# Pairs of tokens per expert gather, and gathers issued between the two halves of a top 16

## The chip, the cores and the metric

The kernel runs on the 8 cores of one Trainium2 chip. Each core computes 32 of the 256 frames (with the earlier frames that it needs) and nothing is exchanged between cores. The metric is the device time of the slowest core, in microseconds (us).

## What is computed

Two layers, each a token mixer and then a PEER channel mixer; at the end a final norm. The change is in PEER alone:

```python
q = (ht @ wq).reshape(T, 8, 2, 128)                # 8 heads
s = einsum("thpk,hpnk->thpn", q, keys)             # 128 keys for each half of a query
sv, si = top_k(s, 16)
cand = sv[:, :, 0, :, None] + sv[:, :, 1, None, :] # 16 x 16 sums
cv, ci = top_k(cand.reshape(T, 8, 256), 16)
expert = i1 * 128 + i2                             # 16 experts per head: 128 picks per token
gw = softmax(cv)                                   # over the 16 picks of one head
act = gelu(einsum("thkd,td->thk", u_tab[expert], ht))
out = einsum("thk,thkd->td", gw * act, v_tab[expert])
```

An expert's row of u (1024 float32) and its row of v lie one behind the other, 8 KB together. A token needs 128 of them, 1.05 MB.

## The kernel before

**The two streams of data.** SyncE loads 124 chunks of weights, 1 MB each, into `ring`, which has 14 slots. It waits before a load only until the work on the chunk 14 places back is done (L336 in the profile's names) and once, ahead of the 9th chunk from the first projection chunk of layer 1 on, until all but two tokens of layer 0 are through PEER (`v_mm`, L335). GpSimd issues the expert gathers (L398): `gather` has 5 buffers (`GBUF`) of 128 partitions x 2048, one gather fills one of them, and from the sixth on a gather waits for the `v` product of the one five places back. Both streams run on the same 16 DMA engines.

**Tokens and layers.** Layer 0 has PEER for 62 tokens on a grid of 64 slots, layer 1 for 32 on 32. So there are 94 gathers. In the top 16 a partition holds a token slot and a group of heads: 2 groups with 4 heads each in layer 0, 4 groups with 2 heads each in layer 1, and the heads of a group are done in two halves, `for half in range(2)`.

**The top 16 of one half** (VectorE): `top16` on the scores in PSUM (L718 to L730), the candidates (L753), `top16` on these, `shifted` (L759) for ScalarE's exponential (L524), the look-up of the keys (L770, L774, L777), `expert` (L779) and `pick_idx` (L783). TensorE then turns `pick_idx` (L975), so that the picks lie along the partitions: the first half of the heads on partitions 0 to 63, the second on 64 to 127, one column per token. VectorE casts the result into `idx` (`take_idx`, L746). Before this, `take_idx(0)` stands behind the first `top16` of half 1, and `take_idx(1)` behind the softmax of all heads (L789 to L793). `pick_w` (L799) is turned into `gate_w` (L987, L808) once for all heads. ScalarE waits for `gate_w` before its first `select`. On TensorE the transposes that make `h_rows` (L982) stand behind the turn of half 0's picks.

**Early gathers.** In layer 0 no gather is issued before both halves are there. In layer 1 the first four tokens (`EARLY`) are gathered in two pieces: the lower 64 partitions when half 0's indices are there, the upper 64, through `idx_upper`, when half 1's are. The scratch of `top16` lies in a gather buffer that is not used by these.

**The loop over tokens.** For each: ScalarE writes `sel` (L532), TensorE broadcasts the token's row of `h_rows` to all partitions (L998), VectorE takes the 128 dot products with u (L816), ScalarE applies gelu and multiplies by the gate into column 63 of a zeroed `wz` (L544, L549), TensorE adds the weighted v rows into the token's row of PSUM (L1016). Between tokens VectorE does the `ada` steps (L577, L580) for the next layer's modulation vectors, and TensorE sums them (L863). The last gather of layer 1 is cut into two column halves, so that its u part lands first.

Of the kernel before, what the change touches and what calls it, by code (L numbers as in the profile page):

```python
# [20 lines left out]
U32 = mybir.dt.uint32  # L21
# [4 lines left out]
P = 128  # L26
D = 1024
# [67 lines left out]
def build(nc, x, vectors, mask_in, inv_in, weights, experts, out):  # L95
    ctx = ExitStack()
    with ctx:
        def sb(name, shape, dt=F32):
            return ctx.enter_context(nc.sbuf_tensor(name, shape, dt))
# [33 lines left out]
        gate_w = sb("gate_w", [P, 64])  # L133
        idx = sb("idx", [P, 64], U32)

        idx_upper = sb("idx_upper", [64, 64], U32)
# [27 lines left out]
        flat = gather[:, :, :].rearrange("p b n -> p (b n)")  # L164
        at = [0]
# [14 lines left out]
        PICK_BANK, GATE_BANK = MEAN_BANK, 1  # L180
# [111 lines left out]
        EARLY = (0, GBUF - 1)  # L292
        SPARE = [(BEFORE[l] + EARLY[l]) % GBUF if EARLY[l] else 0 for l in range(DEPTH)]
        early_tokens = [BEFORE[l] + i for l in range(DEPTH) for i in range(EARLY[l])]

        def gathers_done(n):

            return 16 * (n // GBUF + 1 + sum(e <= n and e % GBUF == n % GBUF for e in early_tokens))
# [43 lines left out]
        def _(pool):  # L342
# [9 lines left out]
            for l in range(DEPTH):  # L352
                for g in range(GROUPS[l]):
                    pool.memset(group_mask[g * SLOTS[l]:(g + 1) * SLOTS[l], l, g:g + 1], 1.0)
                pool.drain()
            pool.affine_select(out=ident[:, :], in_=ident[:, :], compare_op=ALU.not_equal, fill=1.0,
# [3 lines left out]
            for l in range(DEPTH):  # L360
# [35 lines left out]
                def gather_token(i, rows, places):  # L396
                    n, m = BEFORE[l] + i, FIRST[l] + i
                    pool.indirect_dma_start(  # L398
                        gather[rows, n % GBUF, :], None, experts[l][:, :],
                        bass.IndirectOffsetOnAxis(ap=places[:, m:m + 1], axis=0)).then_inc(gather_full[n % GBUF], 16)  # L400
# [7 lines left out]
                whole = TOKENS[l] - (l == DEPTH - 1)  # L408
                for i in range(EARLY[l], TOKENS[l]):
# [4 lines left out]
                    if i < whole:  # L414
                        gather_token(i, slice(0, P), idx)
                        continue

                    singles = experts[l].rearrange("e (b n) -> (e b) n", b=2)
                    pool.wait_ge(idx_single_ready, 1)
                    for b, full in enumerate((gather_full[n % GBUF], last_v_full)):  # L420
                        pool.indirect_dma_start(
                            gather[:, n % GBUF, b * D:(b + 1) * D], None, singles,
                            bass.IndirectOffsetOnAxis(ap=idx_single[:, b:b + 1], axis=0)).then_inc(full, 16)

        @block.scalar
        def _(act):
# [19 lines left out]
            for l in range(DEPTH):  # L446
# [76 lines left out]
                act.wait_ge(logits_ready, 2 * (l + 1))  # L523
                act.activation(expo[:, 0:s], shifted[:, 0:s], ACT.Exp).then_inc(expo_ready, 1)  # L524


                def select(i):
                    n, m = BEFORE[l] + i, FIRST[l] + i
                    if n >= 2:

                        act.wait_ge(bc_mm, n - 1)
                    act.activation(sel[:, n % 2, :], ident2[:, m:m + 1].broadcast_to([P, P]),  # L532
                                   ACT.Copy).then_inc(sel_ready, 1)
# [3 lines left out]
                act.wait_ge(gate_w_ready, l + 1)  # L537
                select(0)
                for i in range(TOKENS[l]):
                    n, m = BEFORE[l] + i, FIRST[l] + i  # L540
# [3 lines left out]
                    act.activation(acts[:, m:m + 1], dots[:, m:m + 1], ACT.Gelu)  # L544
# [4 lines left out]
                    act.activation(wz[:, n % NWZ, 63:64], acts[:, m:m + 1], ACT.Copy,  # L549
                                   scale=gate_w[:, m:m + 1]).then_inc(wz_ready, 1)  # L550
# [6 lines left out]
        def _(dve):  # L557
# [59 lines left out]
            for l in range(DEPTH):  # L617
# [98 lines left out]
                def top16(values, spare, width, count, best, where):  # L716
# [19 lines left out]
                sizes = (u_n * NKEYS, hg * TOPK * TOPK, hg * TOPK * TOPK, u_n * TOPK * TOPK, u_n * TOPK * TOPK)  # L736
                work, cand, cand2, one_hot, picked = (
                    flat[:, SPARE[l] * CHUNK + sum(sizes[:i]):SPARE[l] * CHUNK + sum(sizes[:i + 1])] for i in range(5))

                def take_idx(half):  # L740

                    dve.wait_ge(picks_mm, 2 * l + half + 1)
                    rows = slice(half * 64, half * 64 + 64)
                    if half == 1 and EARLY[l]:
                        dve.tensor_copy(idx_upper[:, 0:s], ps[0:64, PICK_BANK, 64:64 + s])
                    dve.tensor_copy(idx[rows, 0:s], ps[rows, PICK_BANK, 0:s]).then_inc(idx_ready, 1)  # L746
                for half in range(2):
                    dve.wait_ge(score_mm, 2 * l + half + 1)
                    top16(ps[:, SCORE_BANK + half, :], work, NKEYS, u_n, top_v, top_i)
                    if half == 1:  # L750
                        take_idx(0)
# [12 lines left out]
                    for a, (n, op) in enumerate(((4, ALU.logical_shift_right), (TOPK - 1, ALU.bitwise_and))):  # L764
# [22 lines left out]
                dve.wait_ge(expo_ready, l + 1)  # L787
                by_head = expo[:, 0:s].rearrange("p (h k) -> p h k", k=TOPK)
                dve.tensor_reduce(total[:, 0:2 * hg], by_head, axis=AX.X, op=ALU.add)  # L789
                dve.drain()  # L790
                dve.reciprocal(total_r[:, 0:2 * hg], total[:, 0:2 * hg])
                dve.drain()
                dve.tensor_tensor(shares[:, 0:s].rearrange("p (h k) -> p h k", k=TOPK), by_head,  # L793
                                  total_r[:, 0:2 * hg].unsqueeze(2).broadcast_to([P, 2 * hg, TOPK]), ALU.mult)
                take_idx(1)
                dve.drain()
                for half in range(2):
                    here = shares[:, half * n_pick:(half + 1) * n_pick]
                    last = dve.tensor_tensor(pick_w[:, half, :].rearrange("p (g n) -> p g n", g=GROUPS[l]),  # L799
                                             here.unsqueeze(1).broadcast_to(by_group), groups, ALU.mult)  # L800
                last.then_inc(pick_w_ready, 1)
                if l == DEPTH - 1:
                    for b in range(2):
                        last = dve.tensor_scalar(idx_single[:, b:b + 1], ps[:, PICK_BANK, s - 1:s], 2.0, float(b),
                                                 ALU.mult, ALU.add)
                    last.then_inc(idx_single_ready, 1)
                dve.wait_ge(gate_mm, l + 1)
                dve.tensor_copy(gate_w[:, 0:s], ps[:, GATE_BANK, 0:s]).then_inc(gate_w_ready, 1)  # L808


                for i in range(TOKENS[l]):
                    n, col = BEFORE[l] + i, FIRST[l] + i
# [7 lines left out]
                        accum_out=dots[:, col:col + 1]).then_inc(dot_ready, 1)  # L820
# [25 lines left out]
        def _(pe):  # L846
# [54 lines left out]
            for l in range(DEPTH):  # L901
# [68 lines left out]
                def turn_picks(half):  # L970
                    pe.wait_ge(picks_ready, 2 * l + half + 1)
                    if half == 1 and EARLY[l]:
                        pe.matmul(ps[0:64, PICK_BANK, 64:64 + s], pick_idx[:, half, :], token_ident[:, 0:s], start=True,
                                  stop=True)
                    pe.matmul(ps[half * 64:half * 64 + 64, PICK_BANK, 0:s], pick_idx[:, half, :], token_ident[:, 0:s],  # L975
                              start=True, stop=True).then_inc(picks_mm, 1)
                pe.wait_ge(ident4_ready, 1)
                turn_picks(0)

                pe.wait_ge(h_lo_ready, l + 1)  # L980
                for k in range(KD):
# [3 lines left out]
                turn_picks(1)  # L985
                pe.wait_ge(pick_w_ready, l + 1)
                pe.matmul(ps[:, GATE_BANK, 0:s], pick_w[:, :, :].rearrange("p h n -> p (h n)"), token_ident[:, 0:s],  # L987
                          start=True, stop=True).then_inc(gate_mm, 1)
# [14 lines left out]
                for i in range(TOKENS[l]):  # L1003
                    n, col = BEFORE[l] + i, FIRST[l] + i
# [92 lines left out]
```

## Time and profile before

| | us |
|---|---|
| median of three timed runs | 711.45 |
| lowest, highest | 711.36, 713.34 |
| span of the profiled execution, slowest core (core 1) | 720.0 |
| spans of the eight cores in that execution | 713.6 to 720.0 |
| busy: TensorE, VectorE, ScalarE, GpSimd | 440.3, 382.1, 132.9, 126.5 |
| DMA, mean over the span | 320 GB/s, 230.08 MB |

The page gives the profiled execution's span and no other time of it. The span is from the first to the last instruction. A core's DMA share is the mean busy share of its 16 DMA engines. All times below are from the start of core 1's span, if no other core is named.

### The profile page before, as it was taken

How to read it: one execution, taken by the hardware profiler on the slowest of the kernel's cores; microseconds unless marked ns; L12 is line 12 of the kernel's file. 1: busy time of each engine (PE TensorE's matmuls, PEld its weight loads, DVE VectorE, ACT ScalarE, POOL GpSimd, SP SyncE). 2: the span in 40 equal slices, each digit the busy share in tenths (PEclk: the TensorE clock that was granted, in tenths of full speed). 3: DMA queues.
4: the chain of work that ended last, by engine and by line, in shares of the span. 5: the costliest groups of instructions: out<-in, count | busy, mean ns of one | idle time of the engine just before them, and what ended most of it. 6: DMA issues, size and time to landing. Idle time of an engine off the chain costs nothing.

```text
span 720.0 us, 5898 instructions; the slowest of 8 cores (713.6 to 720.0 us)
## 1 busy us (share of the span) xinstructions
PE 440.3 (61%) x1880; PEld 176.3 (24%) x1880; DVE 382.1 (53%) x665; ACT 132.9 (18%) x436; POOL 126.5 (18%) x149
## 2 busy tenths in 40 slices
PE   0179994656721455856575666775985543566765
PEld 0133332323311111313121221232333222123221
DVE  3745997363394255554535555755381236474434
ACT  3001125002101111111111111223144101122222
POOL 1000033000002131212222222420012004233230
PEclk9998896668965595777578675977897685557555
DMA  8999999999999999999999999996999998999993
GB/s 255 329 337 335 327 329 326 333 339 332 336 327 335 327 336 333 332 330 337 333 337 336 326 339 335 314 337 212 330 337 346 338 331 239 277 326 337 333 334 147
DMA packets 32350, 230.08 MB, mean 320 GB/s; under 512 B 3776, under 2 KB 4032, under 8 KB 4544
## 3 DMA queue, kind: packets, MB, share of 16 engines
q1 hardware_dynamic: 18576, 131.14, 54.2%
q0 software_dynamic: 13744, 98.57, 42.2%
q8 instruction: 15, 0.25, 0.2%
q14 instruction: 15, 0.12, 0.1%
HBM read 229.56 MB, written 0.13 MB: 319 GB/s over the span
## 4 chain that ended last, share of the span: by engine, by line
DMA 53%; PE 23%; DVE 13%; issue 4%; ACT 3%; DVEq 2%; POOL 1%; SPq 0%; ACTq 0%; POOLq 0%
DMA gather<-in_experts,idx 36%; DMA ring<-in_weights 17%; PE ps L883 14%; PE ps L1016 4%; DVE product L816 3%; DVE ada_acc L580 3%; PE ps L863 2%; PE ps L898 1%; PE ps L998 1%; POOL gather L398 1%; DVEq L579 1%; ACT wz L549 1%; DVE gather L723 1%; ACT acts L544 1%; DVE gather L770 1%
## 5 line engine op out<-in xcount | busy, mean ns | idle before, releaser
L1016 PE MATMUL ps<-gather,wz 128*32 128x256 f32 (+1 forms) x504 | 129.5, 735 | 134.9 <-ACT wz L549 132.0
L816 DVE SCALAR_TENSOR_TENSOR product<-gather,ps 128x1024 f32<-128x1024 f32 x94 | 114.8, 1222 | 179.4 <-DMA gather<-in_experts,idx 157.5
L883 PE MATMUL ps<-ring,gather 128*32 128x256 f32 (+2 forms) x768 | 157.2, 581 | 35.5 <-DMA ring<-in_weights 23.2
L398 POOL DMA_INDIRECT gather<-in_experts,idx x93 | 95.7, 1030 | 412.0 <-PE ps L1016 245.8
L580 DVE SCALAR_TENSOR_TENSOR ada_acc<-ring,c_act,ada_acc 128x1024 f32<-128x1024 f32 x84 | 108.0, 1286 | 10.4 <-DMA ring<-in_weights 3.5
L998 PE MATMUL ps<-h_rows,sel 128*128 128x512 f32 x188 | 97.2, 613 | 1.5 <-ACT sel L532 0.8
L883 PEld LDWEIGHTS ps<-ring,gather 128*32 128x32 f32 (+2 forms) x768 | 54.3, 148 | 125.2 <-issue 98.8
L544 ACT ACTIVATE acts<-dots 128x1 f32<-128x1 f32 x94 | 19.2, 204 | 295.5 <-DVE product L816 292.0
L1016 PEld LDWEIGHTS ps<-gather,wz 128*32 128x32 f32 (+1 forms) x504 | 21.8, 154 | 187.5 <-ACT wz L549 181.9
L998 PEld LDWEIGHTS ps<-h_rows,sel 128*128 128x128 f32 x188 | 40.8, 269 | 100.1 <-issue 66.6
L863 PE MATMUL ps<-ones,ada_acc 128*128 128x1 f32 x192 | 34.4, 309 | 33.6 <-DVE ada_acc L580 33.6
L470 ACT ACTIVATE rows_sb<-ps 128x512 f32<-128x512 f32 (+2 forms) x22 | 12.7, 578 | 179.4 <-PE ps L883 175.4
L863 PEld LDWEIGHTS ps<-ones,ada_acc 128*128 128x128 f32 x192 | 35.6, 280 | 35.3 <-DVE ada_acc L580 34.1
L653 DVE TENSOR_TENSOR product<-gather,vecs 128x992 f32<-128x992 f32 x24 | 30.4, 1306 | 1.0
L532 ACT ACTIVATE sel<-ident 128x128 fp32r<-128x128 f32 x94 | 27.5, 294 | 12.6 <-DVE gate_w L808 12.6
L549 ACT ACTIVATE wz<-acts,gate_w 128x1 f32<-128x1 f32 x94 | 27.9, 297 | 6.5
L656 DVE TENSOR_REDUCE gather<-product 128x32 f32<-128x992 f32 x24 | 27.4, 1181 | 0.9
L366 POOL TENSOR_TENSOR gather<-gather,mask 128x376 f32<-128x376 f32 (+1 forms) x4 | 3.2, 800 | 122.2 <-ACT gather L477 122.2
L853 PE MATMUL ps<-red,mean_w 128*128 128x64 f32 (+2 forms) x18 | 5.5, 399 | 29.4 <-DVE red L607 29.4
L898 PE MATMUL ps<-ident,rows_sb 128*128 128x128 f32 (+1 forms) x84 | 14.7, 301 | 6.4 <-ACT rows_sb L470 4.8
L718 DVE MAX8 top_v<-ps 128x8 f32<-128x128 f32 x12 | 2.8, 286 | 28.6 <-PE ps L956 28.6
L975 PE MATMUL ps<-ident,pick_idx 128*64 128x64 f32 (+1 forms) x8 | 1.7, 316 | 24.5 <-DVE pick_idx L783 24.5
(110 smaller groups left out, 232.7 us busy)
## 6 DMA issues: line engine op xcount, KB each, us to landing
ring<-in_weights SPq DMA_DIRECT2D x124, 1024.0 KB, 33.2
gather<-in_experts,idx POOLq DMA_INDIRECT x93
vecs<-in_vectors SPq DMA_DIRECT2D x1, 400.0 KB, 3.8
x_t<-in_x SPq DMA_DIRECT2D x1, 376.0 KB, 4.4
inv<-in_inv SPq DMA_DIRECT2D x1, 128.0 KB, 6.3
out_x<-gather SPq DMA_DIRECT2D x1, 128.0 KB, 1.7
gather<-in_experts,idx_upper POOLq DMA_INDIRECT x4
mask<-in_mask SPq DMA_DIRECT2D x1, 47.0 KB, 5.0
```

Source lines behind the costliest of these rows:

```text
L398: pool.indirect_dma_start(gather[rows, n % GBUF, :], None, experts[l][:, :], bass.IndirectOffsetOnAxis(ap=places[:, m:m + 1], axis=0)).the ...
L532: act.activation(sel[:, n % 2, :], ident2[:, m:m + 1].broadcast_to([P, P]), ACT.Copy).then_inc(sel_ready, 1)
L544: act.activation(acts[:, m:m + 1], dots[:, m:m + 1], ACT.Gelu)
L549: act.activation(wz[:, n % NWZ, 63:64], acts[:, m:m + 1], ACT.Copy, scale=gate_w[:, m:m + 1]).then_inc(wz_ready, 1)
L580: last = dve.scalar_tensor_tensor(acc, w, c_act[:, k:k + 1], acc, ALU.mult, ALU.add)
L653: dve.tensor_tensor(taps[b], windows, w.unsqueeze(1).broadcast_to([P, CONV_T, TAPS]), ALU.mult)
L656: dve.tensor_reduce(conv[:, j, t:t + CONV_T], taps[b], axis=AX.X, op=ALU.add)
L816: dve.scalar_tensor_tensor(product[:, 0, :].rearrange("p (b n) -> p b n", b=2), gather[:, n % GBUF, 0:D].rearrange("p (b n) -> p b n", b=2 ...
L863: last = pe.matmul(ps[:, ADA_BANK, v * KD + j:v * KD + j + 1], ada_acc[:, a % 2, j * P:(j + 1) * P], ones[:, 0:1], start=True, stop=True)
L883: last = pe.matmul(ps[part * count:(part + 1) * count, bank, 0:width], src[:, k, at_:at_ + count], ring[:, slot, w:w + width], start=(k == 0),
L998: last = pe.matmul(ps[:, CAST_BANK + 2 * (n % 2) + half, :], sel[:, n % 2, :], h_rows[:, half * 512:(half + 1) * 512], start=True, stop=True)
L1016: last = pe.matmul(ps[q * s:(q + 1) * s, V_BANK, 0:width], wz[:, n % NWZ, 63 - col:63 - col + s], gather[:, n % GBUF, D + q * width:D + (q ...
```

## The change

One gather no longer brings 128 picks of one token, but the 64 picks of half of the heads for two tokens, still on all 128 partitions: partitions 0 to 63 for the even token of the pair, 64 to 127 for the odd one. The number of gathers stays 94. The slots of half 0 for all pairs come first, then those of half 1. GpSimd issues half 0's gathers as soon as half 0's indices are there, up to the five buffers. `EARLY` and `idx_upper` are gone. The softmax, its turn and the indices are made for each half. `sel` picks two tokens, `wz` has two columns (63 and 64) with `gate_w` as the input and the activations as the scale. The scratch of `top16` in half 1 lies in `rows_sb`. `take_gate(0)` stands where `take_idx(0)` stood. ScalarE's first `select` no longer waits for `gate_w`. The transposes for `h_rows` stand ahead of the turn of half 0's picks.

```diff
+        PAIRS = [t // 2 for t in TOKENS]
+        def slot_of(l, i):
+            half, pair = divmod(i, PAIRS[l])
+            return half, pair, FIRST[l] + 2 * pair
...
-                pool.wait_ge(idx_ready, 2 * l + 1)
-                for i in range(EARLY[l]):
-                    gather_token(i, slice(0, 64), idx[0:64])
-                pool.wait_ge(idx_ready, 2 * l + 2)
-                for i in range(EARLY[l]):
-                    gather_token(i, slice(64, P), idx_upper)
+                for i in range(TOKENS[l]):
+                    half, pair, _ = slot_of(l, i)
+                    if pair == 0:
+                        pool.wait_ge(idx_ready, 2 * l + half + 1)
                     if n >= GBUF:
                         pool.wait_ge(v_mm, n - GBUF + 1)
+                    if l < DEPTH - 1 or n < last_slot:
+                        pool.indirect_dma_start(
+                            gather[:, n % GBUF, :], None, experts[l][:, :],
+                            bass.IndirectOffsetOnAxis(ap=idx[:, half, pair:pair + 1],
+                                                      axis=0)).then_inc(gather_full[n % GBUF], 16)
...
-                act.wait_ge(gate_w_ready, l + 1)
                 select(0)
...
+                    if pair == 0:
+                        act.wait_ge(gate_w_ready, 2 * l + half + 1)
+                    act.activation(wz[:, n % NWZ, 63:65], gate_w[:, half, pair, :], ACT.Copy,
+                                   scale=acts[:, i:i + 1]).then_inc(wz_ready, 1)
...
+                    dve.wait_ge(expo_ready, 2 * l + half + 1)
+                    dve.tensor_reduce(total[:, 0:hg], by_head, axis=AX.X, op=ALU.add)
+                    dve.reciprocal(total_r[:, 0:hg], total[:, 0:hg])
+                    take_idx(half)
+                    dve.tensor_tensor(shares[:, here]...)
+                    dve.tensor_tensor(pick_w[:, half, :]...).then_inc(pick_w_ready, 1)
+                take_gate(1)
...
+                    for a in range(2):
+                        last = pe.matmul(ps[a * 64:(a + 1) * 64, PICK_BANK, half * 32:half * 32 + PAIRS[l]],
+                                         pick_idx[:, half, :], token_ident[:, first:first + 2 * PAIRS[l] - 1:2], ...)
+                for half in range(2):
+                    turn_picks(half)
+                    turn_gates(half)
```

## Rows read from the trace of the kernel before

**Rows 1.** The page: head, and DMA in 40 slices of 18 us
```profile
span 720.0 us, 5898 instructions; the slowest of 8 cores (713.6 to 720.0 us)
...
DMA  8999999999999999999999999996999998999993
GB/s 255 329 337 335 327 329 326 333 339 332 336 327 335 327 336 333 332 330 337 333 337 336 326 339 335 314 337 212 330 337 346 338 331 239 277 326 337 333 334 147
```

**Rows 2.** Stages: stretch, length, busy per engine (count), PEclk, DMA share, GB/s
```profile
208.00:484.00 276.00, 160.76 (x453) 58.03 (x451) 146.09 (x233) 44.56 (x182) 65.49 (x62) 0.70 0.99 332
486.00:494.00 8.00, 7.03 (x22) 1.91 (x22) 3.69 (x6) 1.70 (x7) 0.00 (x0) 0.84 0.30 101
494.00:600.00 106.00, 68.87 (x578) 30.73 (x576) 47.19 (x124) 27.52 (x72) 8.81 (x17) 0.77 0.99 334
600.00:602.00 2.00, 0.00 (x0) 0.00 (x0) 1.78 (x7) 0.02 (x1) 1.73 (x2) 0.50 0.37 57
602.00:622.00 20.00, 7.35 (x30) 3.37 (x30) 8.93 (x28) 3.55 (x11) 7.98 (x10) 0.50 1.01 212
622.00:708.00 86.00, 59.91 (x295) 21.60 (x294) 43.05 (x64) 19.48 (x84) 25.99 (x27) 0.58 0.99 336
```

**Rows 3.** Timeline of GpSimd, layer 1: start, us, what [idle before]
```profile
599.94 0.94 POOL L398 DMA_INDIRECT gather<-in_experts,idx  x1 [54.38 <-DVE idx L746]
...
607.49 0.95 POOL L398 DMA_INDIRECT gather<-in_experts,idx_upper  x1 [3.11 <-DVE idx L746]
...
612.20 0.95 POOL L398 DMA_INDIRECT gather<-in_experts,idx  x1 [0.27 <-issue]
618.88 0.94 POOL L398 DMA_INDIRECT gather<-in_experts,idx  x1 [5.73 <-PE ps L1016]
```

**Rows 4.** Waits of SyncE's weight stream: us in total, times, longest
```profile
SPq L336 <- DVE ada_acc L580: 227.3, 29, 50.3
...
SPq L335 <- PE ps L1016: 61.7, 1, 61.7
```

**Rows 5.** Timeline of GpSimd, layer 0
```profile
224.58 1.11 POOL L398 DMA_INDIRECT gather<-in_experts,idx  x1 [107.66 <-DVE idx L746]
...
240.61 0.94 POOL L398 DMA_INDIRECT gather<-in_experts,idx  x1 [10.09 <-PE ps L1016]
```

**Rows 6.** Timeline of VectorE, layer 0: end of half 0
```profile
206.74 0.23 DVE L783 TENSOR_TENSOR pick_idx<-expert,group_mask 128x64 f32<-128x64 f32 x1
```

**Rows 7.** Timeline of VectorE, layer 1: half 0's end, half 1's end, first slots
```profile
596.30 0.23 DVE L783 TENSOR_TENSOR pick_idx<-expert,group_mask 128x64 f32<-128x64 f32 x1
...
606.07 0.23 DVE L783 TENSOR_TENSOR pick_idx<-expert,group_mask 128x64 f32<-128x64 f32 x1
606.21 0.18 DVE L789 TENSOR_REDUCE total<-expo 128x2 f32<-128x32 f32 x1
...
607.03 0.19 DVE L746 CAST idx<-ps 64x32 uint32<-64x32 f32 x1
607.31 0.36 DVE L799 TENSOR_TENSOR pick_w<-shares,group_mask 128x64 f32<-128x64 f32 x2
...
608.40 0.19 DVE L808 COPY gate_w<-ps 128x32 f32<-128x32 f32 x1 [0.47 <-PE ps L987]
615.61 1.22 DVE L816 SCALAR_TENSOR_TENSOR product<-gather,ps 128x1024 f32<-128x1024 f32 x1 [7.01 <-DMA gather<-in_experts,idx_upper]
...
618.12 1.22 DVE L816 SCALAR_TENSOR_TENSOR product<-gather,ps 128x1024 f32<-128x1024 f32 x1 [1.28 <-DMA gather<-in_experts,idx_upper]
```

**Rows 8.** Timeline of TensorE, layer 1: last scores, transposes for h_rows
```profile
592.48 0.67 PE L956 MATMUL ps<-ring,q_t 128*32 128x128 f32 x16 [0.60 <-ACTq L519]
...
596.99 1.97 PE L982 MATMUL ps<-ident,h_parts 128*128 128x128 f32 x8
```

**Rows 9.** Timeline of ScalarE, layer 1
```profile
599.00 1.02 ACT L521 ACTIVATE h_rows<-ps 128x1024 fp32r<-128x1024 f32 x1 [6.70 <-PE ps L982]
```

**Rows 10.** Windows of core 1: the seam between the layers
```profile
470.00:505.00 35.00, 23.19 (x74) 9.65 (x76) 17.27 (x33) 9.83 (x29) 3.51 (x4) 0.77 0.84 271
```

**Rows 11.** Windows of core 2: the seam, then layer 1's top 16
```profile
470.00:505.00 35.00, 21.48 (x78) 8.27 (x80) 16.71 (x31) 9.32 (x28) 4.00 (x4) 0.77 0.99 339
585.00:640.00 55.00, 29.37 (x148) 11.53 (x140) 35.57 (x90) 10.78 (x37) 18.47 (x18) 0.50 0.96 286
```

**Rows 12.** Windows of core 3: layer 1's top 16
```profile
585.00:640.00 55.00, 26.48 (x154) 10.86 (x150) 34.88 (x104) 10.08 (x34) 16.30 (x17) 0.56 0.93 268
```

More of the change, by code:

```diff
@@ L132, in build @@
         acts = sb("acts", [P, 64])
[L133 to L136 removed]
+        gate_w = sb("gate_w", [P, 2, 32, 2])
+        side = sb("side", [P, 2])
+        idx = sb("idx", [P, 2, 32], U32)
         idx_single = sb("idx_single", [P, 2], U32)
@@ L289, in build @@
         HG = [HEADS // 2 // g for g in GROUPS]
-        EARLY = (0, GBUF - 1)
-        SPARE = [(BEFORE[l] + EARLY[l]) % GBUF if EARLY[l] else 0 for l in range(DEPTH)]
-        early_tokens = [BEFORE[l] + i for l in range(DEPTH) for i in range(EARLY[l])]
+        PAIRS = [t // 2 for t in TOKENS]
+        def slot_of(l, i):
+            half, pair = divmod(i, PAIRS[l])
+            return half, pair, FIRST[l] + 2 * pair
         def gathers_done(n):
-            return 16 * (n // GBUF + 1 + sum(e <= n and e % GBUF == n % GBUF for e in early_tokens))
+            return 16 * (n // GBUF + 1)
         ADA_BETWEEN = ([(0, G2)] + [(1, v) for v in MOD_ORDER[:-1]], [(1, G2)])
@@ L535, in _ @@
                     act.wait_ge(ident2_ready, 1)
-                act.wait_ge(gate_w_ready, l + 1)
                 select(0)
                 for i in range(TOKENS[l]):
-                    n, m = BEFORE[l] + i, FIRST[l] + i
+                    n = BEFORE[l] + i
+                    half, pair, _ = slot_of(l, i)
                     if i + 1 < TOKENS[l]:
@@ L795, in _ @@
[L795 to L806, printed above, removed]
@@ new lines, in _ @@
+                    if l == DEPTH - 1 and half == 1:
+                        for b in range(2):
+                            last = dve.tensor_scalar(idx_single[:, b:b + 1],
+                                                     ps[:, PICK_BANK, 32 + PAIRS[l] - 1:32 + PAIRS[l]], 2.0, float(b),
+                                                     ALU.mult, ALU.add)
+                        last.then_inc(idx_single_ready, 1)
+                    dve.drain()
+                    dve.tensor_tensor(shares[:, here].rearrange("p (h k) -> p h k", k=TOPK), by_head,
+                                      total_r[:, 0:hg].unsqueeze(2).broadcast_to([P, hg, TOPK]), ALU.mult)
@@ L971, in turn_picks, with turn_gates @@
                     pe.wait_ge(picks_ready, 2 * l + half + 1)
[L972 to L978, printed above, removed]
+                    for a in range(2):
+                        first = FIRST[l] + a
+                        last = pe.matmul(ps[a * 64:(a + 1) * 64, PICK_BANK, half * 32:half * 32 + PAIRS[l]],
+                                         pick_idx[:, half, :], token_ident[:, first:first + 2 * PAIRS[l] - 1:2],
+                                         start=True, stop=True)
+                    last.then_inc(picks_mm, 1)
+                def turn_gates(half):
+                    pe.wait_ge(pick_w_ready, 2 * l + half + 1)
+                    for a in range(2):
+                        first, at_ = FIRST[l] + a, GATE_AT + half * 32
+                        last = pe.matmul(ps[a * 64:(a + 1) * 64, PICK_BANK, at_:at_ + PAIRS[l]],
+                                         pick_w[:, half, :], token_ident[:, first:first + 2 * PAIRS[l] - 1:2],
+                                         start=True, stop=True)
+                    last.then_inc(gate_mm, 1)
                 pe.wait_ge(h_lo_ready, l + 1)
@@ L984, in _ @@
                 last.then_inc(rows_mm, 1)
[L985 to L988, printed above, removed]
+                pe.wait_ge(ident4_ready, 1)
+                for half in range(2):
+                    turn_picks(half)
+                    turn_gates(half)
                 def broadcast(i):
```

74 lines of the change are left out of this document (36 added, 38 removed).

## The prediction, made before the changed kernel was timed

> **What bounds the kernel now.** I read the DMA lines of the page first, then the windows by stage, then the timelines of the engines that decide when a gather can start. The page shows 9 tenths or more of DMA time in all but a few slices, at about 333 GB/s [rows 1]. Every byte must come through that stream, and the change moves the same bytes (94 gathers of 1.05 MB, 124 chunks), so the time can only fall where the stream stands still or runs below its rate. Besides the two ends of the span there are two such places. One is the seam between the layers: 101 GB/s for 8 us [rows 2], as the weight stream waits at its gate (61.7 us in one wait, L335 [rows 4]) and the last gathers have landed before the tokens are through. The other is the top 16 of layer 1: the weights end at about 600.5, then 57 GB/s for 2 us and 212 GB/s for 20 us, though the DMA engines count as fully busy (share 1.01), and from 622 on 336 GB/s [rows 2]. In layer 0's PEER the stream has no hole: 332 GB/s at a share of 0.99 from 208 to 484 [rows 2].
>
> **Why 212 GB/s.** The first gathers of layer 1 go to 64 partitions each, four to the lower and four to the upper ones, issued from 599.94 and from 607.49 [rows 3]. Eight halves are 4.19 MB, and at 212 GB/s they take 19.8 us; from the first bytes at about 602.3 that ends at 622.1, where the rate goes back up. A queue that writes to 64 partitions at a time keeps all engines busy at 63% of the rate (212/336). The slow stretch goes on after 609, when VectorE has nothing to do until 615.61 [rows 7], so it isn't the top 16 beside it.
>
> The Trainium skill explains such a row: SBUF — State Buffer, section Door 1: The DMA port swizzle, says that partitions 0 to 63 reach 8 of the 16 ports, and measures 196 GB/s against 328 for all 128. By its ratio (0.60) the stretch would run at 201 GB/s as an estimate from that page; the trace has 212.
>
> **The change, part by part.**
>
> *Full width in layer 1.* From 600 to 622 the core moved 2 x 0.057 + 20 x 0.212 = 4.35 MB [rows 2]. At 336 GB/s that is 13.0 us. So 9.0 us of those 22 are lost now, about 7.3 of them to the half width (19.8 us against 12.5 for 4.19 MB) and 1.7 to the late start. The change takes away all of it, if the first gather can start when the weights end and the five buffers last until the sixth gather.
>
> *When the first gather starts.* `pick_idx` of half 0 ends at 596.5 [rows 7]. Today's second half gives the delays behind it: from there (606.3) to the end of `take_idx` at 607.22 and the issue at 607.49 [rows 3, 7] are 1.2 us. That gives 597.7. The exponential of half 0 could hold it up: it stands behind `h_rows` on ScalarE, and that behind the transposes. These move ahead: the scores end at 593.15, the transposes take 1.97 us [rows 8], the copy 1.02 [rows 9], with hand-overs some 596.6, and so nothing or 0.3 us is added. The first issue today comes at 599.94 and its bytes flow at about 602.3, 2.3 us later [rows 2, 3]. From 597.7 to 598.0 this gives 600.0 to 600.3, and the weights end at 600.5. The late start is gone; this has a margin of only 0.2 to 0.5 us.
>
> *Whether five buffers last.* They are 5.24 MB, 15.6 us at 336 GB/s, so until 616.1. VectorE's order gets the softmax, `take_idx` and `pick_w` of half 0 between the halves, and behind them waits the whole second top 16: from 606.21 to 607.67 they take 1.46 us today for all heads [rows 7], and I take 1.3 for one half, as these instructions are so small that half the columns save little. The moved gates change places with the moved indices, one cast against one product, nothing. So half 1's `pick_idx` ends at 607.6 instead of 606.3. `gate_w` is ready 2.3 us behind `pick_idx` now (608.59 [rows 7]), hence at about 610.0. The first slot's product can then start at once; today the sixth gather's issue follows the first product's start by 3.27 us (615.61 to 618.88 [rows 3, 7]), and its bytes come 2.3 us after: 615.6. The margin is 0.5 us. From then on slots follow each other in 2.5 us where data lie ready (615.61 to 618.12 [rows 7]), against the 3.1 us that 1.05 MB take at 336 GB/s. So the stream doesn't break again. The two hand-overs may cost 0 to 1 us; I take 0.5.
>
> *Layer 0.* The first gather moves from 224.58 [rows 5] to behind 206.97 [rows 6], some 208.1, 16.5 us earlier. This is worth nothing by my reckoning. The stream is full all that time, so five early gathers (5.24 MB) push as many bytes of weights back. The weight stream reaches its gate 61.7 us before it opens [rows 4], and then only gathers are left. At that point both kernels have moved the same bytes through a full stream, thus at the same time. That the loop starts earlier only moves its waits. The bounds: 0 if the stream stays full, and at best 16.5 us if the start of the loop were what counts.
>
> *The seam.* It loses 35 x (1 - 271/335) = 6.7 us on core 1 [rows 10] and nothing on core 2 (339 GB/s [rows 11]) with the same program. It hangs on how far the last products lag behind the last gathers. Nothing in the change touches that; yet it can fall out otherwise. I take 0, with -3 to +3 us.
>
> *In the loop.* `sel`, `wz` and the products of L1016 keep their count and nearly their shape; a two-column `wz` write instead of one is nothing beside 0.6 us of slack per slot (3.1 against 2.5).
>
> *The other cores.* They set the time if core 1 gains more than they do. Against 335 GB/s core 2 loses 55 x (1 - 286/335) = 8.0 us between 585 and 640 and core 3 11.0 us [rows 11, 12]; the six not cited lie between or hardly outside. The slowest core's 9.0 is in the middle and it leads by 1.3 us or more, so it stays the slowest.
>
> **The sum.** 720.0 - 9.0 + 0.5 = 711.5 us of span. The timed median, 711.45, is 1.2% below the span; the loss is DMA time in both, so I take the same 8.5 us off: 703.0 us.
>
> **A rule that speaks against it.** In layer 0 five gathers are now issued beside VectorE's second top 16. In layer 1 four already are: 0.94 us for the first, 0.95 for one when VectorE is through [rows 3], no difference. The Trainium skill, SBUF — State Buffer, section SBUF: two separate sides, warns that GpSimd can't write the descriptors of its DMAs while VectorE holds the port pair that they share. Held through the whole half it would delay gathers by a half's length; the trace doesn't agree for these instructions.
>
> **The rivals.**
>
> *A broken hand-over.* The sixth gather comes late, because the softmax of half 0 or its wait for the exponential costs more than 1.3 us, and each us beyond the margin of 0.5 costs one. With twice the price for both halves and a late first start, 3 to 5 us of the 9.0 stay lost: 707. For it: margins of 0.2 to 0.5 us; against: all terms are rows of the same instructions.
>
> *Slower: the low rate belongs to gathers that start beside a top 16, and not to 64 partitions.* Then full-width gathers start at 212 GB/s too. Layer 1: 5.24 MB take 24.7 us, until 625.3, when today 4.35 + 3.3 x 0.336 = 5.46 MB are through: 0.7 us worse. Layer 0: from 208.1 to 224.6 at 212 instead of 332, 16.5 x (1 - 212/332) = 6.0 us. Together 711.45 + 6.7 = 718. It decides once the early rate is below some 257 GB/s, where the loss in layer 0 (3.7) and the 4.8 us that stay lost in layer 1 eat the 8.5. Against: the match of 19.8 us with the eight halves, and the slow stretch beside an idle VectorE.
>
> *Layer 0 gains too.* The 16.5 us come through in part: 711.45 - 8.5 - 8 = 695 or less. Against: the full stream [rows 2].
>
> *The change doesn't do what it says:* the first gather of layer 1 isn't issued before the second half, through the order on ScalarE or TensorE. Full width alone then gives 7.3 us less what the later loop costs: the stream would stand from 600.5 to about 611, 10.5 us: about 713.
>
> **How the numbers follow.** Forecast, 703.0 within 700 and 706 (a lag of 3 us at the seam either way): 0.66. Broken hand-over, about 707: 0.16. Layer 0 gains too, 695: 0.06. Slow early gathers, 718: 0.07. No early issue, 713: 0.05. The range 699.5 to 709.0 holds the first two, 0.82. Bounds at 0.3% (2.1 us), about what a measurement can tell from no change: 709.3 and 713.6. Faster: 0.66 + 0.16 + 0.06 less a little of the broken hand-over, 0.86; slower: 0.08; within 0.3%: 0.06.
>
> **What would show it.** Right: layer 1's first gather issued near 598 on core 1, 600 to 622 at over 320 GB/s, the sixth gather's issue near 613 to 614, and 94 whole gathers at 3.1 us each to the end. In layer 0 the first issue at about 208, the seam within 3 us of where it was. Wrong: a rate under 300 GB/s in full-width early gathers, a hole around 616, a seam that moved by more than 3 us, or a first product in layer 1 later than 611.

## The result, and the profile after

The changed kernel takes 704.92 us (median of four, 703.85 to 706.71) where the kernel before, run beside it, takes 711.4 (711.26 to 713.34): a ratio of 0.9916, 95% interval 0.9896 to 0.9936. That is 6.0 us off, between 4.6 and 7.4. Forecast were 8.5 us and 703.0, range 699.5 to 709.0.

Two parts of the page of the changed kernel, the head and the DMA of the core with the longest span, core 2 (slices of 17.6 us):

```profile
span 702.4 us, 5953 instructions; the slowest of 8 cores (695.9 to 702.4 us)
...
DMA  8999999999999999999999999899999998999993
GB/s 260 335 337 340 337 342 329 341 344 341 339 335 337 342 340 337 336 333 345 335 338 339 336 334 333 299 313 326 316 333 348 345 341 310 314 332 342 333 342 144
```

The 34th and 35th slice, 239 and 277 GB/s in [rows 1], have 310 and 314. The profiled span fell by 17.6 us, the timed runs by 6.0. The difference isn't the change. In every execution of this document for which both are known, the time is some 2 us above the longest span (704.36 against 702.4 here), so the profiled execution of before, with a span of 720.0, took some 722 us (an estimate from these) and not 711. Outside the top 16 its stream ran at 332 to 336 GB/s [rows 2], in this profile at 337. So within a profile I compare against its own rate. The slowest core isn't the same one either: core 1 before, now core 2, with core 1 at 697.7.

The windows of core 2, to set beside the last three lines of [rows 2] (stretch, length, busy per engine, PEclk, DMA share, GB/s):

```profile
494.00:588.00 94.00, 71.17 (x574) 31.52 (x574) 41.87 (x104) 24.82 (x69) 7.87 (x16) 0.71 0.99 337
588.00:594.00 6.00, 0.32 (x4) 0.22 (x4) 5.33 (x27) 0.00 (x0) 4.53 (x5) 0.58 0.72 243
594.00:606.00 12.00, 5.54 (x30) 2.66 (x30) 7.49 (x25) 3.29 (x10) 1.13 (x2) 0.50 0.99 333
606.00:609.00 3.00, 2.76 (x20) 0.92 (x12) 2.14 (x4) 1.01 (x4) 1.34 (x2) 0.74 0.76 221
609.00:680.00 71.00, 49.81 (x248) 18.66 (x247) 38.14 (x55) 16.38 (x71) 24.11 (x24) 0.56 1.00 337
```

The 20 us at 212 GB/s are gone: the early gathers, on all partitions now, move at 333. Two holes are left. From 588 to 594 the core loses 6 x (1 - 243/337) = 1.7 us, from 606 to 609 another 1.0. GpSimd's timeline shows the ends of both (start, us, what, idle before it and who ended that), layer 0's first gather ahead of them:

```profile
206.38 1.11 POOL L414 DMA_INDIRECT gather<-in_experts,idx  x1 [86.44 <-DVE idx L747]
...
588.25 0.97 POOL L414 DMA_INDIRECT gather<-in_experts,idx  x1 [47.83 <-DVE idx L747]
...
593.26 0.94 POOL L414 DMA_INDIRECT gather<-in_experts,idx  x1 [0.30 <-issue]
604.65 0.94 POOL L414 DMA_INDIRECT gather<-in_experts,idx  x1 [10.46 <-PE ps L1038]
```

The sixth gather goes out 16.4 us after the first. Five buffers carry the stream for 15.6, so it stands for the difference and a little more.

VectorE on the same core, to set beside [rows 7]:

```profile
586.51 0.23 DVE L798 TENSOR_TENSOR pick_idx<-expert,group_mask 128x64 f32<-128x64 f32 x1
587.51 0.17 DVE L805 TENSOR_REDUCE total<-expo 128x1 f32<-128x16 f32 x1 [0.77 <-ACT expo L528]
...
597.94 0.23 DVE L798 TENSOR_TENSOR pick_idx<-expert,group_mask 128x64 f32<-128x64 f32 x1
...
601.32 1.22 DVE L830 SCALAR_TENSOR_TENSOR product<-gather,ps 128x1024 f32<-128x1024 f32 x1 [1.09 <-PE ps L1020]
```

and what it waited for, on TensorE and ScalarE of that core, to set beside [rows 8, 9]:

```profile
583.31 1.11 PE L970 MATMUL ps<-ring,q_t 128*32 128x128 f32 x16 [0.60 <-ACTq L521]
584.35 1.96 PE L1004 MATMUL ps<-ident,h_parts 128*128 128x128 f32 x8
```

```profile
586.35 1.02 ACT L523 ACTIVATE h_rows<-ps 128x1024 fp32r<-128x1024 f32 x1 [3.22 <-PE ps L1004]
587.27 0.21 ACT L528 ACTIVATE expo<-shifted 128x16 f32<-128x16 f32 x1
```

Scores of half 1, transposes, `h_rows`, exponential of half 0, softmax, indices: one chain, and on core 2 VectorE waits 0.77 us at its end. It is 2.38 us on core 1 of the same execution:

```profile
582.84 0.17 DVE L805 TENSOR_REDUCE total<-expo 128x1 f32<-128x16 f32 x1 [2.38 <-ACT expo L528]
```

The second hole has two parts. Half 1 ends 11.43 us after half 0 (586.51 to 597.94); before it was 9.60 on this core and 9.77 on core 1 [rows 7]. Of the 1.83 us more, 0.77 are that wait; the other 1.06 are the softmax, `take_idx` and `pick_w` of half 0, forecast at 1.3. Then the first product starts 3.38 us after the start of half 1's `pick_idx`, and 1.09 of it is a wait for the first broadcast (L1020), which stands behind the turn of half 1's gates in TensorE's queue.

To compare cores and runs I add up one measure from the windows of 2 us: each window's length times (1 - its rate / the core's own rate from 640 to 680), over 50 us from 10 before layer 1's first gather on. This is the stream lost in layer 1's top 16. Mean of eight cores: 8.6 us before (7.5 to 10.9), 2.2 in the changed kernel (1.3 to 3.6), 2.1 in a second profile of it, taken on another chip. The fall, 6.4 us, matches the gain that was timed (4.6 to 7.4). The same measure from 465 to 515, the seam between the layers: 3.8 before (1.0 to 7.2), 2.5 and 3.5 after (0.1 to 5.9 and 1.2 to 8.3), with the spread between cores as wide as ever.

### The profile page after: what moved, and what is told of

Same layout as the page of the kernel before. It is cut to its first block, busy times and chain, and to the rows that moved or that the text cites. A ratio compares the mean times of both kernels' runs of the same rounds, so it can differ in the third digit from the quotient of the medians.

```text
span 702.4 us, 5953 instructions; the slowest of 8 cores (695.9 to 702.4 us)
## 1 busy us (share of the span) xinstructions
PE 457.3 (65%) x1898; PEld 185.3 (26%) x1898; DVE 381.5 (54%) x672; ACT 132.5 (19%) x438; POOL 124.8 (18%) x148
## 4 chain that ended last, share of the span: by engine, by line
DMA 46%; PE 32%; DVE 13%; issue 3%; ACT 3%; DVEq 2%; SPq 0%; ACTq 0%; POOLq 0%
DMA gather<-in_experts,idx 34%; PE ps L897 18%; DMA ring<-in_weights 12%; PE ps L1038 5%; PE ps L877 3%; DVE product L830 3%; DVE ada_acc L587 2%; PE ps L1020 2%; PE ps L912 2%; ACT wz L556 1%; DVEq L829 1%; ACT acts L549 1%; DVE red L614 1%; PE ps L867 1%; DVE parts L792 0%
## 5 line engine op out<-in xcount | busy, mean ns | idle before, releaser
L897 PE MATMUL ps<-ring,gather 128*32 128x256 f32 (+2 forms) x768 | 166.3, 615 | 19.6 <-DMA ring<-in_weights 5.7
L414 POOL DMA_INDIRECT gather<-in_experts,idx x93 | 98.8, 1063 | 394.3 <-PE ps L1038 257.0
L1020 PE MATMUL ps<-h_rows,sel 128*128 128x512 f32 x188 | 98.1, 619 | 0.0
L897 PEld LDWEIGHTS ps<-ring,gather 128*32 128x32 f32 (+2 forms) x768 | 57.5, 155 | 113.9 <-issue 95.7
L1020 PEld LDWEIGHTS ps<-h_rows,sel 128*128 128x128 f32 x188 | 41.1, 271 | 98.5 <-issue 61.0
L877 PE MATMUL ps<-ones,ada_acc 128*128 128x1 f32 x192 | 37.6, 326 | 33.9 <-DVE ada_acc L587 33.9
L877 PEld LDWEIGHTS ps<-ones,ada_acc 128*128 128x128 f32 x192 | 39.0, 304 | 35.6 <-DVE ada_acc L587 34.4
L556 ACT ACTIVATE wz<-gate_w,acts 128x2 f32<-128x2 f32 x94 | 27.8, 296 | 6.9 <-issue 0.3
L988 PE MATMUL ps<-ident,pick_idx 128*64 128x31 f32 (+1 forms) x16 | 1.6, 275 | 30.6 <-DVE pick_idx L798 30.6
```

Of the source, the lines that this page charges most:

```text
L414: pool.indirect_dma_start(gather[:, n % GBUF, :], None, experts[l][:, :], bass.IndirectOffsetOnAxis(ap=idx[:, half, pair:pair + 1], axis=0 ...
L556: act.activation(wz[:, n % NWZ, 63:65], gate_w[:, half, pair, :], ACT.Copy, scale=acts[:, i:i + 1]).then_inc(wz_ready, 1)
L877: last = pe.matmul(ps[:, ADA_BANK, v * KD + j:v * KD + j + 1], ada_acc[:, a % 2, j * P:(j + 1) * P], ones[:, 0:1], start=True, stop=True)
L897: last = pe.matmul(ps[part * count:(part + 1) * count, bank, 0:width], src[:, k, at_:at_ + count], ring[:, slot, w:w + width], start=(k == 0),
L1020: last = pe.matmul(ps[:, CAST_BANK + 2 * (n % 2) + half, :], sel[:, n % 2, :], h_rows[:, half * 512:(half + 1) * 512], start=True, stop=True)
```

## The experiments

The two runs on the start, the one with all lower pieces first and the one without the old early pieces were made on one chip, with the kernel before at 710.9 us (25 executions). The run with neighbouring pieces and the three on the seam were on a second chip (721.7), those on the two holes on a third (722.3), where the changed kernel stands beside them again. So ratios to the kernel before are compared.

**Where the gain is: the early start, layer by layer.** In layer 0 alone, then in layer 1 alone, GpSimd waits for both halves:

```diff
-                        pool.wait_ge(idx_ready, 2 * l + half + 1)
+                        pool.wait_ge(idx_ready, 2 * l + (2 if l == 0 else half + 1))
```

> The changed kernel, but in layer 0 GpSimd waits for both halves' indices before its first gather, as in the kernel before. Theory (the DMA stream is full there, so earlier gathers only push weights back): no change against the changed kernel's 704.9 us, within 1.5 us. Rival (layer 0's head start of 16 us counts): 709 to 720 us.

Measured: 703.75 us (703.09 to 704.88), ratio 0.9905 (0.9869 to 0.9941). The first gather of layer 0 went out at 221.03 on core 2 in place of 206.38, and it cost nothing that can be told: the interval reaches from 3 us below the changed kernel to 2 us above.

The other run has the same line with `l == 1`.

> The changed kernel, but in layer 1 GpSimd waits for both halves' indices before its first gather; the gathers stay on 128 partitions. Theory: the stream stands from the end of the weights until the second half's indices are there, some 11 to 12 us, where the changed kernel's two gaps cost about 2.5 us: 704.9 + 9 = 714 us. Rival (the full width alone brought the gain): 705 to 706 us.

Measured: 713.7 us (712.6 to 716.21), ratio 1.0042 (1.0025 to 1.0059), 9 us slower than the changed kernel. The window of core 2 between the end of the weights and the first bytes of a gather:

```profile
590.00:602.00 12.00, 1.93 (x11) 1.60 (x12) 9.14 (x42) 1.90 (x4) 1.71 (x2) 0.54 0.13 44
```

44 GB/s for 12 us; the first gather was issued at 599.99. The measure above has 11.5 us of stream lost, 9.2 more than the changed kernel. So a 15 us head start is worth nothing in layer 0, where the weights fill the stream, and 9 us in layer 1, where they have run out. Full width alone, without the early start, is even slower than the kernel before (1.0042).

**Width or start.** The first four gathers of layer 1 go out as early as in the changed kernel, but in two pieces each, all lower 64 partitions first:

```diff
+        SPLIT = [BEFORE[1] + i for i in range(GBUF - 1)]
...
+                def piece(n, upper):
+                    rows = slice(64, P) if upper else slice(0, 64)
...
+                    pool.indirect_dma_start(gather[rows, n % GBUF, :], ...)
...
+                    for upper in (False, True):
+                        for e in SPLIT:
+                            piece(e, upper)
```

> The changed kernel, but the first four gathers of layer 1 go out as two pieces each, first the lower 64 partitions of all four, then the upper 64, all issued beside the second top 16. Same bytes, same start. Theory (a queue that fills 64 partitions at a time runs at 63% of the rate): 4.19 MB take 19.8 us in place of 12.5, less about 1 us because the gap before the sixth gather is covered: 704.9 + 6.3 = 711 us, and 212 GB/s in the trace. Rival (it was the start of the gathers that was slow, not the width): 705 us and over 320 GB/s.

Measured: 710.33 us (708.38 to 712.16), ratio 0.9994 (0.9978 to 1.001): 5.4 us slower than the changed kernel by the medians, its gain all but gone. Windows of the slowest core, core 0:

```profile
590.00:592.00 2.00, 0.40 (x4) 0.29 (x4) 1.85 (x12) 0.00 (x0) 1.70 (x2) 0.50 1.02 352
592.00:612.00 20.00, 5.89 (x30) 2.66 (x30) 10.44 (x38) 3.29 (x10) 7.76 (x9) 0.50 1.01 213
612.00:690.00 78.00, 53.15 (x272) 20.04 (x268) 41.41 (x60) 17.53 (x75) 25.63 (x26) 0.61 0.99 332
```

213 GB/s for 20 us at full DMA share, as in [rows 2], though the pieces started early and at once. The measure has 7.3 us lost. So the rate doesn't belong to the start. A piece has not only half the width, it also has half the bytes (0.5 MB), and that could be a reason too. The last gather of layer 1 tells the two apart: both kernels issue it as two column halves, 0.5 MB each, over all 128 partitions. On core 2 of the changed kernel, whose stream ends at about 691, most of these bytes move in this window:

```profile
688.00:690.00 2.00, 0.83 (x6) 0.20 (x8) 1.01 (x2) 0.70 (x3) 0.00 (x0) 0.50 0.98 389
```

389 GB/s: half the bytes at full width aren't slow. The rate belongs to the width.

Then the pieces of one buffer right behind each other, the two loops exchanged:

> The changed kernel, the first four gathers of layer 1 in two pieces each as in the run before, but upper and lower piece of one buffer right behind each other in the queue. If each DMA engine serves its own pieces without waiting for the others, neighbouring pieces overlap and the rate is that of whole gathers: ratio to the kernel before 0.991 to 0.994 and over 300 GB/s. If every piece keeps to all engines and half of the width is the limit, it is as slow as all lower pieces first: 0.999 and 212 GB/s. I expect the second, as 64 partitions kept all engines busy.

Measured: ratio 0.9983 (0.9963 to 1.0003), and in two windows of its slowest core, core 3, while the pieces move:

```profile
606.00:610.00 4.00, 1.47 (x10) 1.23 (x11) 2.42 (x12) 0.06 (x1) 1.93 (x2) 0.50 1.02 227
610.00:614.00 4.00, 2.73 (x13) 1.11 (x12) 1.23 (x2) 0.70 (x3) 0.01 (x1) 0.50 1.02 223
```

225 GB/s. Lower and upper pieces next to each other hardly help (6.1 us lost on average, against 7.3 with all lower ones first, on the first chip); of the gathers tried here only those over 128 partitions in one transfer have the full rate. The Trainium skill says the same in DMA: Bandwidth & Descriptors, Rules for kernel authors: two transfers to disjoint partition halves serialize, as both spray over all 16 engines. The trace agrees: the DMA share is 1.02, and the rate is 67% of that of whole gathers.

**What the old early pieces were worth.** The kernel before without them:

```diff
-        EARLY = (0, GBUF - 1)
+        EARLY = (0, 0)
```

> The kernel before, with no early gathers in layer 1 (EARLY = (0, 0)): whole gathers of 128 partitions from the moment both halves are there. Theory: the stream stands from 600.5 to about 609.8 in the profiled execution's times, 9.3 us, where the kernel before loses 9.0 us of stream to its late, half-wide pieces: no change, 711 to 712 us. Rival (the early pieces were worth the bytes they brought, 0.8 MB before 607, and more): 713.5 to 717 us.

Measured: 712.36 us (710.97 to 713.19), ratio 1.0022 (1.0008 to 1.0037). Its slowest core, core 3, has nothing on the stream while VectorE does the second top 16:

```profile
590.00:592.00 2.00, 0.00 (x0) 0.00 (x0) 1.70 (x7) 0.23 (x1) 0.00 (x0) 0.50 0.00 0
592.00:594.00 2.00, 0.10 (x1) 0.10 (x2) 1.72 (x5) 0.00 (x0) 0.00 (x0) 0.50 0.00 0
594.00:596.00 2.00, 0.96 (x4) 0.69 (x4) 1.30 (x8) 0.00 (x0) 0.57 (x1) 0.50 0.00 0
```

It lost 9.0 us of stream there against 8.6 with the pieces. A stream that stands for 9 us and one that runs at 63% for 20 come to nearly the same; the early half-wide pieces had brought 1.6 us (0.6 to 2.6 by the interval), more than the none that was expected and less than the rival's. The stream lost accounts for 0.4 of it, the rest is open.

**Closing the two holes.** First the changed kernel again:

> The changed kernel as it is, on the same chip as the next three, so that they can be compared with it: 704 to 705 us.

Measured: 715.74 us (713.39 to 718.46), ratio 0.9913 (0.9885 to 0.9941). The absolute expectation was off with the chip, the ratio is that of the first comparison.

Half 0's exponential ahead of `h_rows`, and its turned picks ahead of the transposes:

```diff
+                exponential(0)
                 act.wait_ge(rows_mm, l + 1)
                 act.activation(h_rows[:, :]...)
-                for half in range(2):
-                    ... ACT.Exp ...
+                exponential(1)
...
+                turn_picks(0)
                 pe.wait_ge(h_lo_ready, l + 1)
...
```

> The changed kernel, with half 0's exponential ahead of the copy of h_rows on ScalarE and half 0's turned picks ahead of the transposes on TensorE. Theory (the first gap of layer 1's stream comes from VectorE's wait of 0.8 to 2.4 us for that exponential): the first gather goes out 1.2 us behind half 0's pick_idx on every core, in place of 1.5 to 3.1; 0.5 to 1.5 us faster than the changed kernel beside it. Rival (the gaps aren't what the forecast missed): no change.

Measured: 714.29 us, ratio 0.9889 (0.9862 to 0.9915). In the profile the first gather is issued 1.03 us after the end of half 0's `pick_idx` on each of the eight cores, in place of 0.9 to 3.1. On core 1:

```profile
596.89 0.23 DVE L800 TENSOR_TENSOR pick_idx<-expert,group_mask 128x64 f32<-128x64 f32 x1
597.03 0.16 DVE L807 TENSOR_REDUCE total<-expo 128x1 f32<-128x16 f32 x1
...
597.70 0.17 DVE L749 CAST idx<-ps 128x16 uint32<-128x16 f32 x1 [0.27 <-PE ps L990]
```

The first broadcast ahead of half 1's turns, the first `select` ahead of half 1's exponential, and `take_gate(1)` behind the first product (the last of the three is shown):

```diff
                     accum_out=dots[:, i:i + 1]).then_inc(dot_ready, 1)
+                    if i == 0:
+                        take_gate(1)
...
```

> The changed kernel, with the first broadcast ahead of half 1's turned picks on TensorE, the first select ahead of half 1's exponential on ScalarE, and half 1's gates taken behind the first product on VectorE. Theory (the second gap, before the sixth gather, comes from half 1's gates and the first broadcast standing in front of the first product): the first product starts within 0.3 us of pick_w, the sixth gather goes out about 2 us earlier, and the time falls by 0.5 to 1.0 us. Rival: no change.

Measured: 714.86 us, ratio 0.9894 (0.9868 to 0.992). The first product follows the start of half 1's `pick_idx` by 1.69 us in place of 3.38, the sixth gather the first by 14.7 in place of 16.4. On core 2:

```profile
609.50 0.23 DVE L800 TENSOR_TENSOR pick_idx<-expert,group_mask 128x64 f32<-128x64 f32 x1
...
610.88 0.23 DVE L821 TENSOR_TENSOR pick_w<-shares,group_mask 128x64 f32<-128x64 f32 x1
611.19 1.22 DVE L831 SCALAR_TENSOR_TENSOR product<-gather,ps 128x1024 f32<-128x1024 f32 x1
...
612.34 0.19 DVE L756 TENSOR_TENSOR gate_w<-ps,side 128x32 f32<-128x32 f32 x1
```

Both:

> Both of these together. Theory: both gaps closed, 1.5 to 2.5 us faster than the changed kernel beside it, and no stretch under 300 GB/s between the end of the weights and 640 us. Rival: no change.

Measured: 715.72 us (713.29 to 716.91), ratio 0.991 (0.9886 to 0.9934). The stream lost in the top 16 went from 2.1 us (the changed kernel) to 1.4, 1.5 and 0.7 with the one, the other and both, so both mechanisms are there and both repairs do what they say. But the expectation of no stretch under 300 GB/s missed. What is left is mostly at the first gather, on some cores only. On core 3, which issued it at 595.47:

```profile
597.00:599.00 2.00, 0.98 (x6) 0.61 (x5) 1.78 (x12) 1.14 (x2) 1.59 (x2) 0.50 0.70 193
```

The times of the whole kernel don't show the repairs: the intervals of these four runs overlap almost wholly, and both together came out no better than neither. Of the 1.4 us that should come off, nothing can be confirmed with intervals some 4 us wide.

**The seam.** What is left, 0 to 8 us by core, lies there. I opened the gate of the weights two products of layer 0 earlier, in the changed kernel (in it `v_mm` counts gathers, each with half of the picks of two tokens; the expectations call them tokens):

```diff
-                    sp.wait_ge(v_mm, TOKENS[0] - 2)
+                    sp.wait_ge(v_mm, TOKENS[0] - 4)
```

> The changed kernel, with the weight stream's gate at the end of layer 0 opened two tokens earlier (v_mm of TOKENS[0] - 4). Theory (the core that stands longest at the seam sets the time, 1 to 8 us of stream lost there by core): the seam's loss falls by 1 to 3 us on the worst cores and the ratio to the kernel before goes from 0.991 to about 0.988. Rival (the seam's loss is caught up later, or weights beside the last gathers delay the last tokens as much): no change, 0.991.

Measured: 717.09 us, ratio 0.9934 (0.9913 to 0.9954); the forecast of 0.988 missed. The seam's loss is 4.8 us on average. The same with both repairs:

> Both repairs of layer 1 (half 0's exponential first, first broadcast early) and the gate two tokens earlier. Theory: with the seam shortened the repairs show: ratio to the kernel before about 0.986. Rival: 0.991.

Measured: 716.95 us, ratio 0.9931 (0.9911 to 0.9951), 5.3 us lost at the seam; the forecast of 0.986 missed too. In the times this can't be told from no change, as the intervals overlap with those of the old gate (0.9885 to 0.9941 and 0.9886 to 0.9934), nor in the seam's loss, which was 2.4 to 5.1 us in the profiles with the old gate. The waits do show it: SyncE's longest wait for a ring slot that TensorE still uses was 10 to 15 us on every core with the old gate and is 15 to 26 in these two. And with the gate four products earlier than it was:

> The same with the gate four tokens earlier (TOKENS[0] - 6), when the last gathers are still to land. Theory: no hole at the seam on any core, ratio about 0.983 to 0.985. Rival (weights push the last gathers back and the tokens of layer 0 end later): no better than the gate two tokens earlier, or worse.

Measured: 726.01 us (724.54 to 727.71), ratio 1.0059 (1.0038 to 1.0081), 8.9 us lost. The rival held. In the run with both repairs and the old gate (on the third chip), core 0 loses 0.9 us at the seam; its windows:

```profile
500.00:510.00 10.00, 10.00 (x42) 3.56 (x40) 0.00 (x0) 0.71 (x2) 0.00 (x0) 0.83 1.00 326
510.00:520.00 10.00, 10.00 (x48) 3.35 (x46) 8.07 (x11) 2.33 (x9) 2.19 (x2) 1.00 1.00 334
```

and VectorE's first step of the norm ahead of layer 1:

```profile
493.54 1.06 DVE L616 TENSOR_REDUCE red<-gather 128x64 f32<-128x512 f32 x1 [0.72 <-ACT gather L437]
```

With the gate four products earlier (on the second chip), core 0 again, its windows:

```profile
500.00:510.00 10.00, 3.09 (x8) 1.01 (x8) 3.46 (x5) 3.21 (x6) 0.00 (x0) 0.50 0.54 189
510.00:520.00 10.00, 7.49 (x24) 2.91 (x26) 3.42 (x12) 1.80 (x3) 0.00 (x0) 0.60 0.10 25
```

and VectorE's last product of layer 0 and the same step of the norm:

```profile
501.24 1.22 DVE L831 SCALAR_TENSOR_TENSOR product<-gather,ps 128x1024 f32<-128x1024 f32 x1 [4.83 <-DMA gather<-in_experts,idx]
...
509.15 1.07 DVE L616 TENSOR_REDUCE red<-gather 128x64 f32<-128x512 f32 x1 [0.72 <-ACT gather L437]
```

The weights crowd the last gathers. SyncE issues the first of them at 475.00, 4 us ahead of layer 0's last gather, and with the old gate at 483.64, 9 us behind it. VectorE waits 3.4 to 5.5 us for each of the last four gathers (4.83 for the last), where it waited 1.4 to 2.1. Layer 1 starts 15.6 us later (4.1 us of it were there when the last gather of layer 0 was issued, at 478.99 against 474.88, so not all of it is this), and by then the ring's slots are full and SyncE waits for TensorE (38.6 us in one wait, 13.7 in the run with the old gate). On all eight cores that wait is 36 to 39 us. The hole doesn't close, it moves to 503 to 520 and grows. The gate where it stood is the better one.

## Why the prediction was right, and where its terms were off

**Full width.** Right. 9.0 us of stream lost on core 1 were the basis, 8.6 is the mean of all cores; whole gathers move at 333 GB/s, and the run with two pieces brings 213 GB/s and the old time back. The rival that laid the low rate on the start falls with it.

**Layer 0 is worth nothing.** Right: taking its head start of 15 us away changed nothing that could be told (703.75 against 704.92). From 205 to 225 core 2 moves 336 GB/s in the changed kernel, the five early gathers among the weights. Their issues, beside VectorE's second top 16, took 0.94 us each (the first 1.11, as before), and those of layer 1 0.93 to 1.03: the rule that spoke against the change did no harm here.

**Early start in layer 1.** Right in kind and size: without it the kernel takes 713.7, which is also what I gave for the rival in which the change doesn't do this (713).

**The two hand-overs.** This is the term that was mis-sized. I had 0 to 1 us, taken as 0.5; the stream lost there is 2.1 to 2.2 on average and up to 3.9 us on a core. First, I allowed nothing or 0.3 us for the exponential that waits behind `h_rows`. The chain itself was priced near enough: I had some 3.4 us from the last scores to the end of `h_rows`, and VectorE goes on 3.1 us after the last scores on each core on which it waits, so it waits for what is left of these when half 0's `pick_idx` ends. I had read how long after the last scores that is from core 1, 3.4 us. But on the eight cores of that execution it ranges from 1.0 to 3.4, and on core 1 of the changed kernel it was 0.7. VectorE waits up to 2.4 us. Second, the margin at the end of the weights wasn't there. I took 600.5 from a window of 2 us. Windows of half a us on core 1 before:

```profile
599.00:599.50 0.50, 0.00 (x0) 0.00 (x0) 0.43 (x4) 0.50 (x1) 0.00 (x0) 0.50 0.90 377
599.50:600.00 0.50, 0.00 (x0) 0.00 (x0) 0.50 (x3) 0.50 (x1) 0.06 (x1) 0.50 0.43 180
600.00:600.50 0.50, 0.00 (x0) 0.00 (x0) 0.42 (x2) 0.02 (x1) 0.50 (x1) 0.50 0.04 16
```

The weights end at about 599.8, ahead of the 600.0 to 600.3 at which I had the first bytes. And on core 2 of the changed kernel, which issued its first gather at 588.25, the rate is back only from about 591.5, 3.2 us later, where I took 2.3:

```profile
591.00:591.50 0.50, 0.00 (x0) 0.00 (x0) 0.44 (x3) 0.00 (x0) 0.50 (x1) 0.50 0.52 131
591.50:592.00 0.50, 0.00 (x0) 0.00 (x0) 0.48 (x3) 0.00 (x0) 0.21 (x1) 0.50 0.74 295
592.00:592.50 0.50, 0.00 (x0) 0.00 (x0) 0.43 (x2) 0.00 (x0) 0.48 (x1) 0.50 1.13 442
```

Third, my path from `pick_idx` to the first product let the product start at once when `gate_w` is ready. The product needs the broadcast too, which TensorE has behind half 1's turns: it waits another 1.09 us and starts 3.38 us after the start of `pick_idx`, where my path gives 2.5. So the rival with the broken hand-over was in part what happened, and of the signs of being wrong the second hole is one. The result is 8.5 - 6.0 = 2.5 us short of the forecast, of which these holes account for 1.6 (2.1 less the 0.5 assumed) and core 1's 9.0 against the mean of 8.6 for 0.4. The rest is inside the interval of the measurement.

**The seam.** Forecast as unchanged with 3 us either way. On average it was: 3.8 us lost before, 2.5 and 3.5 after. On core 1, on which the forecast was worked out, it fell from 7.2 to 0.7, so that the seam hardly counts in the result is luck: what core 1 got rid of there, other cores had. That it hangs on the lag of the last products stays an argument. What the runs show is that a gate four products earlier makes it worse.

**The slowest core.** I had core 1 stay the slowest. It didn't (697.7 against 702.4), and in the four timed executions of the changed kernel the longest span was on core 2, 6, 1 and 0. The number didn't suffer much from it, as the time follows the mean of the cores: their stream lost fell by 6.4 us in the top 16, and 6.0 were timed.

**What stays open.** Why closing most of the two holes can't be seen in the time. The seam costs between 0 and 8 us by core and execution, and the slowest core is timed; a gain of 1.4 us drowns in that, or is given back there. The seam's mean was 3.5 us in the changed kernel's profile, 3.7 and 5.1 with one repair each and 2.4 with both, which points neither way, with one profile each. No run tells these two apart.

## What to carry to other kernels

When a stream bounds the kernel, price a change by what it does to the stream's holes and to its rate: the same head start was worth 9 us where the stream had run dry and 0 where it was full. Gather over all 128 partitions even if that means mixing two tokens in one transfer; a transfer to half of them kept all engines busy at 63% of the rate. And when a margin of a few tenths of a us decides, read it on every core and in windows as fine as the margin: the distance that decided here ranged from 0.7 to 3.4 us over the cores of two executions, and the core that was slowest in one wasn't in the other.

## What I had not expected of the hardware

Two half-wide gathers next to each other in one queue, lower and upper partitions of the same buffer, ran at 225 GB/s in place of 213, far from the 333 of a whole one, though together they name the same bytes and partitions. And weights let in four products earlier beside the last gathers cost 1.5% of the time (1.0059 against 0.991): transfers let into a full stream some 9 us early delayed the ones that were waited for, and each of the last four gathers was waited for 3.4 to 5.5 us in place of 1.4 to 2.1. Two products earlier, the ratio was 0.2% higher, which is inside the intervals.
